# Expert products of a decoder trunk: float32 replaced by three passes of high and low parts

**Profiler page.** How to read it: one execution, slowest core, us unless ns; L and a number is a source line. 1 busy time by engine, 2 the same in 40 slices (tenths; PEclk the granted TensorE clock), 3 DMA queues, 4 the chain that set the end, 5 groups by cost and what they waited for, 6 DMA issues and landing times.

```text
span 2639.3 us, 42728 instructions
## 1 busy us (share of the span) xinstructions
PE 2380.0 (90%) x17150; PEld 2264.9 (86%) x17150; DVE 898.8 (34%) x1468; ACT 540.3 (20%) x1022; POOL 985.0 (37%) x1397
## 2 busy tenths in 40 slices
PE   8998789899999987999999788889599999999993
PEld 8988768899999977998989778867599999999993
DVE  3684323311011267566666533413301000000004
ACT  2351221310011033222333211321200000100103
POOL 4557525688888845233333005535100000000001
PEclk9999899899999998899999768899689999999996
DMA  7214441222222222111121102541255677788884
GB/s 288 98 64 151 147 178 62 96 87 80 89 83 90 74 81 75 43 59 51 59 59 59 35 18 88 184 153 65 101 191 185 213 241 242 231 267 272 273 283 161
DMA packets 98648, 348.06 MB, mean 132 GB/s; under 512 B 13504, under 2 KB 18752, under 8 KB 93616
## 3 DMA queue, kind: packets, MB, share of 16 engines
q1 hardware_dynamic: 73136, 279.08, 31.5%
q10 hardware_dynamic: 19328, 45.18, 5.0%
q0 software_dynamic: 6016, 21.43, 2.3%
HBM read 319.19 MB, written 26.47 MB: 131 GB/s over the span
## 4 chain that ended last, share of the span: by engine, by line
PE 63%; issue 15%; DVE 10%; POOL 5%; DMA 4%; ACT 3%; ACTq 0%; POOLq 0%; DVEq 0%; SPq 0%
PE ps L550 25%; PE ps L1138 14%; PE ps L1153 8%; PE ps L788 4%; POOL wl L472 3%; DMA raw<-weights 3%; POOL wh L468 2%; PE ps L651 1%; DVE x L1762 1%; PE ps L1000 1%; PE ps L996 1%; PE ps L979 1%; PE ps L655 1%; PE ps L835 1%; DVE x L1750 1%
## 5 line engine op out<-in xcount | busy, mean ns | idle before, releaser
L468 POOL TENSOR_TENSOR wh<-raw,tab 128x256 fp32r<-128x256 f32 x672 | 438.8, 684 | 898.0 <-PE ps L550 603.1
L472 POOL TENSOR_TENSOR wl<-raw,wh 128x256 fp32r<-128x256 f32 x672 | 518.6, 803 | 0.0
L1138 PE MATMUL ps<-work,raw 128*128 128x128 f32 (+6 forms) x3072 | 424.2, 299 | 13.2 <-DMA raw<-weights 10.8
L1138 PEld LDWEIGHTS ps<-work,raw 128*128 128x128 f32 x3072 | 419.5, 191 | 16.7 <-issue 5.1
L550 PE MATMUL ps<-xh,wh 128*128 128x272 f32 x2048 | 314.4, 305 | 56.4 <-POOL wl L472 13.1
L550 PEld LDWEIGHTS ps<-xh,wh 128*128 128x128 f32 x2048 | 284.3, 200 | 70.0 <-issue 20.8
L550 PE MATMUL ps<-xh,wl 128*128 128x272 f32 x2048 | 303.5, 299 | 0.0
L550 PEld LDWEIGHTS ps<-xh,wl 128*128 128x128 f32 x2048 | 281.7, 198 | 1.8 <-issue 0.5
L550 PE MATMUL ps<-xl,wh 128*128 128x272 f32 x2048 | 279.8, 288 | 0.0
L550 PEld LDWEIGHTS ps<-xl,wh 128*128 128x128 f32 x2048 | 264.9, 188 | 0.0
L519 POOL DMA_DIRECT2D rows_y<-moe_h x8 | 4.3, 540 | 656.9 <-DVE moe_h L2243 656.9
(11 more groups left out here) (375 smaller groups left out, 3071.3 us busy)
## 6 DMA issues: line engine op xcount, KB each, us to landing
raw<-weights SPq DMA_DIRECT2D x488, 512.0 KB, 3.7
moe_h<-cache SPq DMA_DIRECT2D x6, 2048.0 KB, 9.6
moe_h<-cache ACTq DMA_DIRECT2D x4, 2048.0 KB, 13.9
work<-cache SPq DMA_DIRECT2D x4, 2048.0 KB, 9.8
moe_h<-rows_x POOLq DMA_DIRECT2D x14, 512.0 KB, 7.5
rows_x<-lnsq ACTq DMA_DIRECT2D x9, 512.0 KB, 11.0
work<-scratch ACTq DMA_DIRECT2D x16, 272.0 KB, 4.2
work<-cache ACTq DMA_DIRECT2D x2, 2048.0 KB, 10.9
```

The source lines that it names most:

```text
L468: nc.gpsimd.tensor_tensor(flat(h1[:, k0:k1]), flat(r1[:, k0:k1]), one_col, MUL).then_inc(pool_hi, 1)
L472: low = nc.gpsimd.tensor_tensor(flat(l1[:, k0:k1]), flat(r1[:, k0:k1]), flat(h1[:, k0:k1]).bitcast(F), SUB)
L1138: last = mm(ps[:, j // 2, (j % 2) * c:(j % 2 + 1) * c], raw[:, slot % RAW, k, :], M_x[:, r % 2, k, 0:c], start=(k == 0), stop=(k == KT - 1))
```

**Timings so far.**

| What | Value |
|---|---|
| Time, median of 3 runs | 2637.31 us (2636.81 to 2639.85) |
| The profiled execution's own time | 2641.07 us |
| Its span | 2639.3 us |
| TensorE busy (MATMUL) | 2380.0 us, 90% |
| TensorE weight loads | 2264.9 us, 86% |
| VectorE, ScalarE, GpSimd busy | 898.8, 540.3, 985.0 us |
| Expert products on the trace | 1923 us to 2589 us |

**Computes.**

```python
def _swiglu(x, w_gu, w_down, f):
    gu = x @ w_gu
    return (jax.nn.silu(gu[..., :f]) * gu[..., f:]) @ w_down

def _moe_ffn(x, router, w_gu, w_down):
    ...
    for e in range(N_EXPERTS):
        y = y + gate[..., e:e + 1] * _swiglu(x, w_gu[e], w_down[e], D_FF_EXPERT)
    return y
```

**Patch.** All eight experts are in FINE. ScalarE rounds each weight slot to its high part, VectorE subtracts to get the low part, both 128x1024 and into a ring of six; four slots are made ahead. The token columns and the hidden rows are split in the same way. Each product becomes three: high x high, high x low, low x high. SyncE now refills a landing slot once the low part is made, not once TensorE has used it. The hidden rows' last low part is a new wait ahead of the down products.

```diff
+FINE = tuple(range(NE))
+HALVED, LEAD = 6, 4
...
+            def halved(g):
+                if g // 36 in FINE:
+                    sp.wait_ge(split_l, KT + fine_slots(g) + 1)
...
+                def product(out, q, k, plain, ah, al, start, stop):
+                    if not fine:
+                        return mm(out, raw[:, (e36 + q) % RAW, k, :], plain, start=start, stop=stop)
+                    i = (nf + q) % HALVED
+                    mm(out, E_h[i][:, k, :], ah, start=start, stop=False)
+                    mm(out, E_h[i][:, k, :], al, start=False, stop=False)
+                    return mm(out, E_l[i][:, k, :], ah, start=False, stop=stop)
...
-                pe.wait_ge(m_h, e12 + FT)
+                if fine:
+                    pe.wait_ge(f_hl, (HALVES + nf // 36 + 1) * FT)
...
+            def weight_high(g):
...
+                if i >= HALVED:
+                    act.wait_ge(w_used, S_MOE + (g - HALVED if fine_slots(g - HALVED) == i - HALVED else g) + 1)
...
+                s(A(E_h[i % HALVED], raw[:, slot % RAW], ACT.Copy), split_h, KT + i + 1)
...
+                def hidden_high(f):
+                    act.wait_ge(m_h, e12 + f + 1)
+                    s(A(M_hh[:, f, 0:c], M_hp[:, f % 2, 0:c], ACT.Copy), f_hh, (HALVES + nf // 36) * FT + f + 1)
                 for f in range(FT):
+                    weight_high(36 * r + 2 * f + LEAD)
+                    weight_high(36 * r + 2 * f + 1 + LEAD)
...
+            def weight_low(g):
...
+                s(V.tensor_tensor(E_l[i % HALVED], raw[:, (S_MOE + g) % RAW], E_h[i % HALVED].bitcast(F), SUB), split_l, KT + i + 1)
...
+                def hidden_low(f):
+                    dve.wait_ge(f_hh, nh + f + 1)
+                    s(V.tensor_tensor(M_hl[:, f, 0:c], M_hp[:, f % 2, 0:c], M_hh[:, f, 0:c].bitcast(F), SUB), f_hl, nh + f + 1)
```

More of the change, by code:

```diff
@@ L66, with fine_slots @@
 NTAB = _n
+def fine_slots(g):
+    return 36 * sum(r in FINE for r in range(g // 36)) + (g % 36 if g < NE * 36 and g // 36 in FINE else 0)
 class Serial:
@@ L130, in sem @@
             return ctx.enter_context(nc.semaphore(name))
+        aligned = lambda at: (at + 31) // 32 * 32
+        before_x = aligned(nc.sbuf_base)
         x = sb("x", [P, KT, T])
@@ L146, in trunk @@
         WORK = 15200
+        at_work = aligned(nc.sbuf_base)
         work = sb("work", [P, WORK])
@@ L151, in trunk @@
         ps = ctx.enter_context(nc.psum_tensor("ps", [P, 8, 512], F))
+        x_r = nc.alloc_sbuf_tensor_at("x_r", [P, KT * T], R, offset=before_x)
+        work_r = nc.alloc_sbuf_tensor_at("work_r", [P, WORK], R, offset=at_work)
         moe_x = nc.alloc_sbuf_tensor_at("moe_x", [P, 2 * KT * T], F, offset=at_x)
@@ L199, in trunk @@
         ld_x, ld_par, ld_tab = sem("ld_x"), sem("ld_par"), sem("ld_tab")
-        x_split_h, x_split_l = sem("x_split_h"), sem("x_split_l")
+        split_h, split_l = sem("split_h"), sem("split_l")
         out_done = sem("out_done")
@@ L238, in trunk @@
         m_sent, m_in, m_x, m_xe = sem("m_sent"), [sem("m_in0"), sem("m_in1")], sem("m_x"), sem("m_xe")
+        m_xl = sem("m_xl")
         m_silu, m_h, m_yt, m_tr, m_ye, m_out = (sem("m_silu"), sem("m_h"), sem("m_yt"), sem("m_tr"),
@@ L347, in trunk @@
         M_tri = tk(P)
-        M_x, M_h = tk(2, KT, CMAX), tk(FT, CMAX)
+        rounded = lambda v: bass.AP(work_r, v.offset, v.ap)
+        M_x, M_h, M_l = tk(2, KT, CMAX), tk(FT, CMAX), tk(FT, CMAX)
+        M_xh, M_hh, M_hl = rounded(M_x), rounded(M_h), rounded(M_l)
+        M_xl = x_r[:, 0:2 * KT * CMAX].rearrange("p (a b c) -> p a b c", a=2, b=KT)
+        E_h, E_l = ([w[:, j] for j in range(SPLIT)] + [flat(v)[:, j * KT * P:(j + 1) * KT * P].rearrange("p (a b) -> p a b", b=P)
+                                                      for j in range(HALVED - SPLIT)] for w, v in ((wh, xh), (wl, xl)))
         C_st, C_mv, C_rs, C_nb = tk(NT, 12), tk(NT, 2), tk(NT, 1), tk(NT, 1)
@@ L352, in trunk @@
         T_x, M_in, M_y = tk(NT, D), [tk(2, D), tk(2, D)], tk(2, D)
-        M_s, M_yt = tk(2, CMAX), tk(2, CMAX)
+        M_s, M_yt, M_hp = tk(2, CMAX), tk(2, CMAX), tk(2, CMAX)
         tk = carve(moe_x, 2 * KT * T)
@@ L438, in _, with expert_weights, multiplied @@
                     turns(S_KV1[3], 4, 28, None, W_KV1 + 12)
-            sp.wait_ge(r_dve, ORDER)
-            for r in range(NE):
+            def expert_weights(r, lo, hi, free):
                 e = sp.value_load(R_ki[0:1, r:r + 1], min_val=0, max_val=NE - 1)
-                for q in range(36):
+                for q in range(lo, hi):
                     slot = S_MOE + 36 * r + q
                     j = slot % RAW
-                    sp.wait_ge(w_used, slot + 1 - RAW)
+                    free(36 * r + q - RAW)
                     sp.dma_start(raw[:, j:j + 1, :, :], I["weights"][ds(e * 36 + (W_MOE + q), 1)].rearrange(
                         "o p (k c) -> p o k c", k=KT)).then_inc(w_in[j], 16)
+            def multiplied(g):
+                sp.wait_ge(w_used, S_MOE + g + 1)
+            def halved(g):
+                if g // 36 in FINE:
+                    sp.wait_ge(split_l, KT + fine_slots(g) + 1)
+                else:
+                    multiplied(g)
+            sp.wait_ge(r_dve, ORDER)
+            expert_weights(0, 0, RAW, multiplied)
+            sp.wait_ge(r_dve, COUNTED)
+            over = sp.value_load(R_over[0:1, 0:1], min_val=0, max_val=1)
+            with sp.If(over > 0):
+                for r in range(NE):
+                    expert_weights(r, 0 if r else RAW, 36, multiplied)
+            with sp.Else():
+                for r in range(NE):
+                    expert_weights(r, 0 if r else RAW, 36, halved)
+            sp.end_ifs()
             sp.wait_ge(out_done, 16 * N_OUT)
@@ L818, in lru_rec @@
                     lin_tile(S_LRU[b] + j, 8 + 4 * (b // 2), j, j, xh, xl, fresh=0 if b == 0 and j == 0 else None,
-                             signals=(x_split_h, x_split_l))
+                             signals=(split_h, split_l))
             def lru_gel(b):
@@ L1123, in turn @@
                     pe.wait_ge(m_xe, KT // 2 * (r + 2))
+                    if r + 1 in FINE:
+                        pe.wait_ge(m_xl, KT // 2 * (fine_slots(36 * (r + 1)) // 36 + 1))
                 last = nc.tensor.transpose(ps[:, 4 + d % 2, 0:P], M_yt[:, d % 2, 0:P], ident)
@@ L1130, in expert, with weights @@
                 c, e12, e36 = CAPS[r], r * FT, S_MOE + r * 36
+                fine, nf = r in FINE, fine_slots(36 * r)
                 pe.wait_ge(m_xe, KT // 2 * (r + 1))
+                if fine:
+                    pe.wait_ge(m_xl, KT // 2 * (nf // 36 + 1))
+                def weights(q):
+                    slot = e36 + q
+                    if fine:
+                        pe.wait_ge(split_l, KT + nf + q + 1)
+                    else:
+                        pe.wait_ge(w_in[slot % RAW], 16 * (slot // RAW + 1))
+                def product(out, q, k, plain, ah, al, start, stop):
[5 more added lines that the diff above has]
+                    return mm(out, E_l[i][:, k, :], ah, start=False, stop=stop)
                 for q in range(24):
-                    slot, g, j = e36 + q, q // 4, q % 4
+                    g, j = q // 4, q % 4
                     if j % 2 == 0:
                         ge(pe, m_h, e12 + g * 2 + (j // 2 - 1))
-                    pe.wait_ge(w_in[slot % RAW], 16 * (slot // RAW + 1))
+                    weights(q)
                     for k in range(KT):
-                        last = mm(ps[:, j // 2, (j % 2) * c:(j % 2 + 1) * c], raw[:, slot % RAW, k, :], M_x[:, r % 2, k, 0:c],
-                                  start=(k == 0), stop=(k == KT - 1))
+                        last = product(ps[:, j // 2, (j % 2) * c:(j % 2 + 1) * c], q, k, M_x[:, r % 2, k, 0:c], M_xh[:, r % 2, k, 0:c],
+                                       M_xl[:, r % 2, k, 0:c], k == 0, k == KT - 1)
                     last.then_inc(w_used, 1)
@@ L1144, in expert @@
                     expert_rows(r + 1)
-                pe.wait_ge(m_h, e12 + FT)
+                if fine:
+                    pe.wait_ge(f_hl, (HALVES + nf // 36 + 1) * FT)
+                else:
+                    pe.wait_ge(m_h, e12 + FT)
                 for q in range(KT * FT):
                     d, f = divmod(q, FT)
-                    slot, k = e36 + 24 + q // KT, q % KT
+                    k = q % KT
                     if k == 0:
-                        pe.wait_ge(w_in[slot % RAW], 16 * (slot // RAW + 1))
+                        weights(24 + q // KT)
                     if f == 0 and d >= 2:
                         pe.wait_ge(m_yt, r * KT + (d - 1))
-                    last = mm(ps[:, 2 + d % 2, 0:c], raw[:, slot % RAW, k, :], M_h[:, f, 0:c],
-                              start=(f == 0), stop=(f == FT - 1))
+                    last = product(ps[:, 2 + d % 2, 0:c], 24 + q // KT, k, M_h[:, f, 0:c], M_hh[:, f, 0:c], M_hl[:, f, 0:c],
+                                   f == 0, f == FT - 1)
```

(73 more changed lines are left out.)

**Estimate beforehand.** TensorE was taken to bound the expert stage: 2637 us before, plus 139 for its records, plus 9, gave 2785 us, though hidden-row low halves and earlier landing-ring release were said to roughly cancel; range 2715 to 2885 us.

**Outcome.** New time over old: 1.0665, so slower.

The changed kernel takes 2812.59 us (median of 4 runs, 2811.05 to 2814.52) against 2637.06 us before in the same comparison: 1.0665 times as long, 95% interval 1.0647 to 1.0682. It is slower by about 175 us.

What follows compares the result with a forecast made beforehand.

Steps and rivals of the forecast that it cites:

- a floor: Expert products on TensorE: loading a 128x128 stationary block sets a least time per record, about 106 ns at 2.4 GHz.
- larger experts roughly break even while small ones lose: Expert stage: if rounded weights load no faster, new records cost 106 to 125 ns whatever their columns.
- main term: Expert products on TensorE: 6,912 one-pass records of 113 ns take 781 us, 139 more than now.
- Splitting off the path: Expert stage: a weight slot takes 2.7 us on TensorE, against about 1.03 on ScalarE and 1.23 on VectorE.
- earlier release of the landing ring: Expert weights: refilling landing slots sooner returns most of the 10.8 us TensorE idles for weight transfers.
- the last low part's wait: Hidden rows, ahead of the down products: their low half adds under 1 us at each of eight boundaries.
- two small terms: Expert stage: hidden rows' low half, under 1 us at eight boundaries, and most of 10.8 us returned, roughly cancel.
- The rival: Expert products: records go by columns plus 12 ns, 538 us in place of 642, kernel near 2535 us; faster 0.17.
- first condition: Expert products on TensorE: rounded stationary blocks load in far fewer clocks, so records can go by their columns.

**Why the prediction was right, and where it was short.**

The forecast was 2785 us, slower, within 2715 to 2885; 2812.59 us was measured.

**Main cause: three records where two stood, each as long as a block takes to load.** The forecast read from float32 records with only 4 columns, 106 ns each at full clock, that loading a 128x128 block is a floor, and supposed that rounded weights load no faster. The trace after has 111 ns a record at 208 columns and at 128 alike. With only 64 of a block's 128 columns loaded, and so half the output rows, records came every 96 ns at 208 columns and every 61 ns at 128 where the clock was 1.00: the floor goes with the 128 stationary columns, as the forecast had it. The kernel with all the splitting but one float32 product in place of three passes took 2643.5 us against 2638.1 before, so the splitting by itself is not the loss.

The page "TensorE: Matmul & The Clock Gate" of the Trainium skill, section "LDWEIGHTS (loading the stationary operand)", gives a load as columns over 1.2 in ns, 107 ns for 128 columns. The 111 ns a record here are 4% above it at full clock; at half clock the records took 207 ns, which that formula, given without a clock, does not cover.

That larger experts roughly break even while small ones lose was right too. At 208 columns two float32 records took 2 x 172 = 344 ns and three rounded ones 3 x 111 = 333; at 128 columns it was 2 x 112 = 224 against 333.

**The size of the main term was right.** It was 6,912 records of 113 ns, 781 us, 139 more than the 642 us that float32 records were busy before. Counted from start to start, the 6,912 took 778 us, 112.6 ns each, in a kernel whose gap ahead of the last down products was filled with spare products, so that the clock stayed up. Counted in the same way the 4,608 before took 630 us: busy time also holds the overlap of a record with the transpose behind it. So the records cost 148 us more.

**Splitting off the path: right.** VectorE and ScalarE were busy for 29 and 26 of 50 us while TensorE had no gap, and the new waits for the hidden rows' last low part sum to 3.4 us where up to 8 were allowed. That earlier release of the landing ring would end the waits for weights was right too: none is left on TensorE. The release matters more than was said: with landing slots held until TensorE had used them, the kernel with the splitting and float32 products took 3157.8 us, against 2643.5 with the earlier release.

**The step that was short: one wait was priced by its own length alone.** The forecast called the last low part's wait under 1 us at each of eight boundaries. At the last one it was 1.6 us, the granted clock fell from 1.00 to 0.50 right behind it, 1.2 GHz, and nearly all of the 288 down records of the last expert ran at about 207 ns. With filler products in that gap the clock stayed at 1.00 and the expert products took 801.5 us in place of 828.6: that wait cost 27 us, about as much as the forecast fell short by. The filled kernel took 2778 us, 7 under the forecast. That the two lie so close is in part luck: the forecast said that its two small terms roughly cancel, and still added 9 us that no term gives. The records cost just about that much more than its main term, and TensorE's waits and the transposes gave back some 12 us that the sum did not have.

The stage's 163 us are therefore about 148 us of records and 27 us of the clock, less 9 us of TensorE's waits and 3 us of transposes, all read from start to start in the traces. Some 8 us of the measured difference lie ahead of the stage: the experts' first rows were ready at 1925.4 us in the trace after and at 1917.2 us before. The kernel with half of each block has the same delay (1925.7), those with the filled gap and with the splitting and float32 products do not (1917.4 and 1917.6). GpSimd's last rounding in the dense layers, which no edit touches, already began 5 us later in the trace after than in the one before (1850.2 against 1845.2 us). Why stays open.

**The rival failed at its first condition.** It had rounded blocks load in far fewer clocks, records go by their columns plus 12 ns, and the kernel end near 2535 us. Whole rounded blocks held records at 111 ns. With the load halved, records did go by their columns, 96 ns at 208 and 61 ns at 128, which is 8 to 9 ns over one clock a column. But the kernel took 2598 us even so, with ScalarE waiting 97 us for weights: TensorE's gain would have met the transfers.

**What to carry to other kernels.**

Before replacing float32 products by three rounded passes, compare the moving columns with the time that the stationary block takes to load: where a pass has fewer columns than hide its load, three passes cost three loads against two. Here 272 columns hid it (125 ns a record) and 128 to 208 did not (111 ns whatever the number). Against float32, whose records grow with the columns, three passes came out about even at 208 columns (333 ns against 344) and lost below; a kernel with only the largest expert split was not run. And look for short gaps on TensorE just ahead of a long run of narrow records: the gap's price can be the clock of all that follows.

**What the runs showed of the hardware beyond that.**

- A gap of 1.6 us was followed by a fall of the clock to 0.50, and gapless one-pass records of 128 columns did not bring it back in the 60 us up to the last product. The length of the gap alone does not decide: in the kernel before, TensorE idled for 1.59 us at 2464.6 us and the clock stayed at 1.00, and after 2.03 us at 2391 us it fell (0.72 from 2395 to 2400 us).
- Other records brought the clock back within 5 to 7 us. Float32 records of 128 columns did, after a gap of over 3 us at the same place, in the kernel with the split and float32 products. Rounded one-pass records of 128 columns on half blocks did, after a wait of 5.9 us (0.54 from 2525 us, 1.00 from 2530 us). And so did the first expert's records in the very kernel after, rounded, one-pass, on whole blocks, but of 208 columns; its first product starts at 1932.6 us:

```profile
1930.00:1935.00 5.00, 2.44 (x12) 2.47 (x13) 4.58 (x6) 3.36 (x5) 0.40 (x1) 0.78 0.69 220
1935.00:1940.00 5.00, 5.00 (x42) 5.00 (x41) 0.00 (x0) 0.15 (x1) 0.00 (x0) 0.88 0.61 202
1940.00:1945.00 5.00, 5.00 (x47) 5.00 (x47) 2.65 (x3) 3.60 (x4) 0.00 (x0) 1.00 0.02 3
```

  So neither the rounding, nor the single pass, nor the 128 columns by itself keeps the clock down. Why the last expert's records stayed at 0.50 is open.
- Sixteen filler records that compute nothing of use took 27 us off the stage.
- A float32 record of 128 columns, two passes of its columns, and a rounded one with one pass have the same distance, 111 ns. Twice 128 columns at 2.4 GHz are 107 ns (208 come to 173 so, and 172 were measured), hardly less than the floor of 111: there a float32 record's second pass costs next to nothing beyond the load.
